# Sliding-window softmax: row maximum and sink exponential in the unit's PSUM bank, and an instruction plan with other durations

## The diff under test

In a unit, the row maximum goes to the first two columns of the unit's own PSUM bank instead of to SBUF, and the sinks' exponential to the next two. VectorE's subtraction of the sinks is gone: ScalarE computes the exponential of sink minus maximum in two activations, one for each head, with the maximum as bias, in place of one activation over both. The bank is handed on when VectorE has added the sums, and no longer when ScalarE has done the exponentials. The wait for the small buffer's old owner moves from the row maximum to the minimum behind it. In the scheduler, durations, lags between engines, transfer rates and the cost of a table load are replaced, and ScalarE's first table is taken as loaded; so the order of all engines, the buffers and the banks can come out otherwise.

```diff
-    return 0.19 + 0.093 * ap + n / 1200.0
+    return 0.175 + 0.07 * ap + n / 1200.0
...
-    return 0.19 + n * 0.0017
+    return 0.19 + n * 0.0019
+
+
+LAG = {("pe", "act"): 0.3, ("pe", "dve"): 0.31, ("pe", "pool"): 0.3, ("pe", "sp"): 0.3,
+       ("act", "pe"): 0.22, ("act", "act"): 0.16, ("act", "dve"): 0.13, ("act", "pool"): 0.2, ("act", "sp"): 0.1,
+       ("dve", "pe"): 0.22, ("dve", "act"): 0.13, ("dve", "dve"): 0.16, ("dve", "pool"): 0.2, ("dve", "sp"): 0.1,
+       ("pool", "pe"): 0.18, ("pool", "act"): 0.12, ("pool", "dve"): 0.2, ("pool", "pool"): 0.18, ("pool", "sp"): 0.1,
+       ("sp", "pe"): 0.15, ("sp", "act"): 0.12, ("sp", "dve"): 0.15, ("sp", "pool"): 0.15, ("sp", "sp"): 0.1}
+ISSUE = {"pe": 0.0, "act": 0.06, "dve": 0.06, "pool": 0.03, "sp": 0.0}
+
+
+def lag(a, e):
+    return LAG.get((a.eng, e), 0.12)
 
...
-        ld.op = self.op("pool", kind, ld, 1.0, gate, [ld.old], lag=0.5,
+        ld.op = self.op("pool", kind, ld, 0.57 if kind == "load_gu" else 0.76, gate, [ld.old], lag=0.5,
...
-        ld.op = self.op("pool", kind, ld, 1.0, [self.fw_loads[3].op], [ld.old], lag=0.3, nbytes=128 * 4096)
+        ld.op = self.op("pool", kind, ld, 0.57, [self.fw_loads[3].op], [ld.old], lag=0.3, nbytes=128 * 4096)
...
         o = self.op("dve", "s_top", s, t_dve(256), [o], [bank, sm])
-        o = self.op("dve", "s_min", s, 0.1, [o, self.sink], [sm])
-        o = self.op("dve", "s_sink", s, 0.1, [o], [sm])
-        o = self.op("act", "exp", s, 2 * (t_act(128, 1) + 0.1) + 0.25, [o], [bank, e, sm], table="exp")
-        r = self.op("dve", "s_total", s, 0.1, [o], [sm])
+        o = self.op("dve", "s_min", s, 0.16, [o, self.sink], [sm])
+        o = self.op("act", "exp", s, 1.15, [o], [bank, e, sm], table="exp")
+        r = self.op("dve", "s_total", s, 0.16, [o], [bank, sm])
         r = self.op("dve", "s_over", s, 0.18, [r], [sm])
...
-        o = self.op("sp", "xpose", s, 0.8, [o], [pm, pt], xpose=True)
-        s.op = self.op("pool", "mask", s, 2 * t_pool(256), [o, self.masks], [pt], lag=2.5)
+        o = self.op("sp", "xpose", s, 1.2, [o], [pm, pt], xpose=True)
+        s.op = self.op("pool", "mask", s, 1.32, [o, self.masks], [pt], lag=2.5)
...
-        x_free, table, left = 0.0, "", len(self.ops)
+        x_free, table, left = 0.0, TABLE["sqrt"], len(self.ops)
...
-                        o.ready = max(o.ready, a.fin + (0.06 if a.eng == o.eng else 0.12) + o.lag)
+                        o.ready = max(o.ready, a.fin + lag(a, o.eng) + o.lag)
...
-                ends = sorted(0.0 if c is None else max(x.fin for x in c.ops) + 0.12 for c in h.ring.held if c is None or c.left == 0)
+                ends = sorted(0.0 if c is None else max(x.fin + lag(x, o.eng) for x in c.ops) for c in h.ring.held if c is None or c.left == 0)
...
-                    length += 1.35
+                    length += 1.45
...
-            free[e] = best + length
+            free[e] = best + length - ISSUE[e]
             if o.xpose:
-                x_free = max(x_free, best + 1.0) + 0.9
-                o.fin = x_free + 2.0
...
-                dma[e] = max(dma[e], best + 1.5) + o.nbytes / 140e3
-                o.fin = dma[e] + 1.5
+                dma[e] = max(dma[e], best + 1.5) + o.nbytes / 164e3
+                o.fin = dma[e] + 0.8
...
-                o.fin = best + length + (0.2 if e == "pe" else 0.0)
+                o.fin = best + length
...
-            free = {"k": k_copied, "v": v_copied, "q": q_copied, "u": u_gelu, "g": v_sq, "bd": pool_out, "score": exp_done,
+            free = {"k": k_copied, "v": v_copied, "q": q_copied, "u": u_gelu, "g": v_sq, "bd": pool_out, "score": s_sum,
...
             def m_bank(s):
@@ -1702,13 +1713,18 @@
                 sv = smb[:, s.slot2, :]
                 ie = s.slots[0]
                 p = s.prevs[1]
+                sc = s.mix.l * 8 + s.gi * 4 + s.ty * 2
+                q.wait_ge(cvec_in, 0)
                 q.wait_ge(s_max, s)
                 if p is not None:
                     eb_free(q, p)
                 for i in range(2):
                     e.activation(out=Eb[:, ie, i, 0:128], in_=half(s, 1)[:, i, :], func=AF.Exp,
                                  bias=sv[:, 2 + i:3 + i], scale=1.0, accum_out=sv[:, 6 + i:7 + i])
-                e.activation(out=sv[:, 8:10], in_=sv[:, 4:6], func=AF.Exp).then_inc(exp_done.sem, exp_done.tick(s))
+                for i in range(2):
+                    ins = e.activation(out=gb(s)[:, 2 + i:3 + i], in_=cvec[:, 62 + sc + i:63 + sc + i], func=AF.Exp,
+                                       bias=sv[:, 2 + i:3 + i], scale=1.0)
+                ins.then_inc(exp_done.sem, exp_done.tick(s))
 
...
             def s_top(s):
+                q.wait_ge(s_step, (s, 1 if s.b == OWNB else 0))
+                e.tensor_reduce(out=gb(s)[:, 0:2], in_=half(s, 1), axis=AX.X, op=ALU.max, negate=True).then_inc(
+                    s_step.sem, s_step.tick((s, 2)))
+
+            def s_min(s):
                 p = s.prevs[0]
-                q.wait_ge(s_step, (s, 1 if s.b == OWNB else 0))
-                if p is not None:
-                    q.wait_ge(p_normed, p)
-                e.tensor_reduce(out=smb[:, s.slot2, 0:2], in_=half(s, 1), axis=AX.X, op=ALU.max, negate=True).then_inc(
-                    s_step.sem, s_step.tick((s, 2)))
-
-            def s_min(s):
                 sv = smb[:, s.slot2, :]
                 sc = s.mix.l * 8 + s.gi * 4 + s.ty * 2
                 q.wait_ge(s_step, (s, 2))
                 q.wait_ge(sink_set, 0)
-                e.tensor_tensor(out=sv[:, 2:4], in0=sv[:, 0:2], in1=nsink[:, sc:sc + 2], op=ALU.min).then_inc(
-                    s_step.sem, s_step.tick((s, 3)))
-
-            def s_sink(s):
-                sv = smb[:, s.slot2, :]
-                sc = s.mix.l * 8 + s.gi * 4 + s.ty * 2
-                q.wait_ge(s_step, (s, 3))
-                e.tensor_tensor(out=sv[:, 4:6], in0=sv[:, 2:4], in1=nsink[:, sc:sc + 2], op=ALU.subtract).then_inc(
+                if p is not None:
+                    q.wait_ge(p_normed, p)
+                e.tensor_tensor(out=sv[:, 2:4], in0=gb(s)[:, 0:2], in1=nsink[:, sc:sc + 2], op=ALU.min).then_inc(
                     s_max.sem, s_max.tick(s))
 
             def s_total(s):
                 sv = smb[:, s.slot2, :]
                 q.wait_ge(exp_done, s)
-                e.tensor_tensor(out=sv[:, 10:12], in0=sv[:, 6:8], in1=sv[:, 8:10], op=ALU.add).then_inc(s_sum.sem, s_sum.tick(s))
+                e.tensor_tensor(out=sv[:, 10:12], in0=gb(s)[:, 2:4], in1=sv[:, 6:8], op=ALU.add).then_inc(s_sum.sem, s_sum.tick(s))
 
```

More of the change, by code:

```diff
@@ L381, in norm_tile @@
         for k in range(5 if tail else 8):
-            h.op = self.op("dve", "scale", (h, k), t_dve(n), [o, copied, h.op], [bank])
+            h.op = self.op("dve", "scale", (h, k), t_dve(n) + 0.055, [o, copied, h.op], [bank])
             nm.steps["scale", ti, k] = h.op
@@ L602, in g_tile @@
             o = self.op("act", "vgelu", s, t_act(256), [s.op], [bank, s.up], table="gelu")
-            s.op = self.op("act", "vsquare", s, t_act(256) + 0.1, [o, last and last.up], [bank, s.up])
+            s.op = self.op("act", "vsquare", s, t_act(256), [o, last and last.up], [bank, s.up])
             steps.append(s)
@@ L608, in g_tile @@
         for s in steps:
-            s.op = self.op("dve", "vnorm", s, t_dve(256) * 1.2, [g.op, self.vng], [s.up])
+            s.op = self.op("dve", "vnorm", s, 0.6, [g.op, self.vng], [s.up])
         g.prev = s.op
@@ L634, in p_tile @@
             for h in range(2):
-                d = self.op("dve", "pdiff", (s, h), t_dve(no) * 1.3, [o, old and old.bd_op], [(ea, eb)[h]])
+                d = self.op("dve", "pdiff", (s, h), t_dve(no) * 1.12, [o, old and old.bd_op], [(ea, eb)[h]])
                 if o0 <= OWNB < a1:
@@ L844, in schedule @@
                 if not (table in HAS_TANH if o.table == "tanh" else table == TABLE[o.table]):
-                    length += 1.35
+                    length += 1.45
                     table = TABLE[o.table]
             o.start = best
-            free[e] = best + length
+            free[e] = best + length - ISSUE[e]
             if o.xpose:
-                x_free = max(x_free, best + 1.0) + 0.9
-                o.fin = x_free + 2.0
+                x_free = max(x_free, best + 1.0) + 0.5
+                o.fin = x_free + 1.6
             elif o.nbytes:
-                dma[e] = max(dma[e], best + 1.5) + o.nbytes / 140e3
-                o.fin = dma[e] + 1.5
+                dma[e] = max(dma[e], best + 1.5) + o.nbytes / 164e3
+                o.fin = dma[e] + 0.8
             else:
-                o.fin = best + length + (0.2 if e == "pe" else 0.0)
+                o.fin = best + length
             for h in o.holds:
@@ L1939, in s_top @@
             def s_top(s):
-                p = s.prevs[0]
                 q.wait_ge(s_step, (s, 1 if s.b == OWNB else 0))
-                if p is not None:
-                    q.wait_ge(p_normed, p)
```

(5 more changed lines are left out.)

## The program it belongs to

```python
def reference(x, ...):
    for l in range(2):
        x = x + 0.5 * swiglu(rms_norm(x), ...)      # 1024 -> 2816 -> 1024
        z = rms_norm(x) @ w_in[l]                   # 1536 columns: q k v | u v | pool
        y = concat(sliding_window_attention(q, k, v, attn_sinks[l]),
                   chunked_spatial_gating(...), multiscale_pool(...))
        x = x + y @ w_out[l]
        x = x + 0.5 * swiglu(rms_norm(x), ...)
    return rms_norm(x)

def sliding_window_attention(q, k, v, sinks):       # blocks and window of 128, 8 heads
    ...
    m = jnp.maximum(jnp.max(scores, axis=-1, keepdims=True), sink)
    p = jnp.exp(scores - m)
    p = p / (jnp.sum(p, axis=-1, keepdims=True) + jnp.exp(sink - m))
    ...
```

## The kernel as it stood

| | |
|---|---|
| time, median of 3 (lowest to highest) | 2376.47 us (2374.76 to 2378.37) |
| the profiled execution's own time | 2375.28 us |
| its span, slowest core (all cores) | 2373.7 us (2357.6 to 2373.7) |
| busy: PE / DVE / ACT / POOL | 97% / 62% / 37% / 44% |
| granted TensorE clock, by core | 0.993 to 0.995 |

### One profiled run, no edit

How to read it: one execution, slowest core, us unless ns; L and a number is a source line. 1 busy time by engine, 2 the same in 40 slices (tenths; PEclk the granted TensorE clock), 3 DMA queues, 4 the chain that set the end, 5 groups by cost and what they waited for, 6 DMA issues and landing times.

```text
span 2373.7 us, 44193 instructions; the slowest of 8 cores (2357.6 to 2373.7 us)
## 1 busy us (share of the span) xinstructions
PE 2292.6 (97%) x13349; PEld 1213.2 (51%) x13349; DVE 1482.1 (62%) x2890; ACT 870.1 (37%) x1930; POOL 1051.3 (44%) x1310
## 2 busy tenths in 40 slices
PE   6999999999999999899999999999999999999997
PEld 3566666555555445454455445554454644544344
DVE  4633365876565774846664666657858479574666
ACT  4311155432155332333333333453324543233335
POOL 2200133663124563555545555335734166436663
PEclk9999999999999999999999999999999999999999
DMA  9544434444434445344443444444455355454554
GB/s 216 89 70 67 67 59 81 69 75 78 67 61 83 77 77 89 62 64 76 71 76 64 67 68 71 74 83 75 77 88 77 64 89 83 63 81 72 106 103 120
DMA packets 111590, 189.83 MB, mean 80 GB/s; under 512 B 44288, under 2 KB 78208, under 8 KB 110720
## 3 DMA queue, kind: packets, MB, share of 16 engines
q0 software_dynamic: 66640, 159.93, 42.1%
q1 hardware_dynamic: 44720, 27.08, 4.4%
HBM read 329.83 MB, written 8.39 MB: 142 GB/s over the span
## 4 chain that ended last, share of the span: by engine, by line
PE 88%; DMA 3%; DVE 3%; issue 2%; ACT 1%; POOL 1%; SPq 0%; DVEq 0%; POOLq 0%; ACTq 0%
PE PS L1285 35%; PE PS L1310 25%; PE PS L1317 14%; PE PS L1383 5%; PE PS L1455 5%; PE PS L1392 2%; DMA s_PTs<-s_Pm 2%; PE PS L1407 1%; DVE s_aT L1838 1%; DMA s_X<-xT 1%; PE PS L1421 1%; DMA s_FW<-wgu 0%; DVE s_QT L1801 0%; POOL s_accb L2150 0%; DVE s_X L1849 0%
## 5 line engine op out<-in xcount | busy, mean ns | idle before, releaser
L1285 PE MATMUL PS<-s_H,s_FW 128*128 128x512 bf16 (+2 forms) x5088 | 917.6, 336 | 3.6 <-DMA s_FW<-wgu 3.6
L1310 PE MATMUL PS<-s_aT,s_FW 128*128 128x512 bf16 (+3 forms) x3600 | 680.2, 344 | 4.1 <-DVE s_X L1849 3.8
L1285 PEld LDWEIGHTS PS<-s_H,s_FW 128*128 128x128 bf16 x5088 | 472.6, 98 | 410.8 <-issue 12.2
L1310 PEld LDWEIGHTS PS<-s_aT,s_FW 128*128 128x128 bf16 x3600 | 334.9, 98 | 312.1 <-issue 14.8
L1849 DVE SCALAR_TENSOR_TENSOR s_X<-PS,s_X 128x512 f32<-128x512 f32 (+3 forms) x656 | 380.6, 596 | 169.3 <-PE PS L1310 166.7
L1784 DVE TENSOR_TENSOR s_aT<-s_stm,PS 128x512 bf16<-128x512 f32 (+2 forms) x318 | 182.0, 573 | 184.2 <-PE PS L1285 177.9
L2070 POOL DMA_DIRECT2D s_FW<-wgu x176 | 99.7, 567 | 336.7 <-PE PS L1310 218.8
L2075 POOL DMA_DIRECT2D s_FW<-wdn x128 | 94.8, 740 | 340.5 <-PE PS L1285 234.7
L1589 ACT ACTIVATE s_sqb<-s_X 128x768 bf16<-128x768 f32 (+2 forms) x176 | 132.9, 775 | 245.3 <-DVE s_X L1849 118.2
L1536 ACT ACTIVATE s_stm<-PS 128x512 f32<-128x512 f32 (+1 forms) x198 | 111.2, 561 | 274.8 <-PE PS L1285 268.1
L1766 DVE SCALAR_TENSOR_TENSOR s_stm<-s_stm,PS 128x512 f32<-128x512 f32 (+1 forms) x198 | 126.8, 640 | 102.7 <-ACT s_stm L1536 101.4
(11 more groups left out here) (107 smaller groups left out, 2504.4 us busy)
## 6 DMA issues: line engine op xcount, KB each, us to landing
s_FW<-wgu POOLq DMA_DIRECT2D x176, 512.0 KB, 5.5
s_FW<-wdn POOLq DMA_DIRECT2D x64, 384.0 KB, 4.6
s_FW<-wdn POOLq DMA_DIRECT2D x64, 320.0 KB, 4.3
s_MW<-win POOLq DMA_DIRECT2D x24, 512.0 KB, 5.6
s_MW<-wout POOLq DMA_DIRECT2D x16, 512.0 KB, 5.5
s_X<-xT SPq DMA_DIRECT2D x5, 1536.0 KB, 16.1
out<-s_X SPq DMA_DIRECT2D x6, 768.0 KB, 4.7
out<-s_X SPq DMA_DIRECT2D x6, 512.0 KB, 3.5
```

Of the source, the lines that this page charges most:

```text
L1285: ins = e.matmul(fb(s)[:, 0:n], lhsT=FW[:, s.load.slot, o + k * 128:o + (k + 1) * 128], rhs=H[:, k, s.a0 * 128:s.a1 * 128], start=k == 0, ...
L1310: ins = e.matmul(fb(s)[:, 0:n], lhsT=FW[:, s.load.slot, w0 + j * 128:w0 + (j + 1) * 128], rhs=aT[:, j, l0:l0 + n], start=j == 0, stop=j == ...
```

## Forecast, written ahead of the run

TensorE, busy 97% of the span, was taken as the bound; 1 us from the shorter unit plus about 8 us from the new order made 9 us less, 2367.5 us, range 2348 to 2385.

## On the chip

Run time stayed within half a per cent, down by 0.39%.

The changed kernel takes 2368.39 us against 2376.47 us (medians of all 5 runs each); the ratio is 0.9961, with a 95% interval of 0.9943 to 0.9978, so it is faster by 0.2% to 0.6%.

A forecast was written before the change was run, and what follows sets the result against it.

The forecast's parts named there:

- TensorE is the bound and only its idle time can be won: Whole kernel: TensorE busy 97% of the span, multiplications the same before and after; only its idle time can change.
- A quarter to a third of 28 us of waits: Mixers and three SwiGLU runs: better durations and lags let the scheduler fill gaps with other matmuls, winning about 8 us.
- the four waits that made up the 28.0 us: TensorE waits: ScalarE's copies at products of sums 11.4 and 6.3 us, value matmul for masks 6.7, score matmul's bank 3.6.
- the waits won would be spread over mixers and products: The 28.0 us within reach lie inside the mixers and the three SwiGLU runs that form products of sums.
- The shorter unit worth 1 us directly: Mixer units: chain shorter by some tenths of a microsecond at best; engines have slack, so 1 us won.
- VectorE 31 us less, ScalarE 27 us more: Units: VectorE loses a 242 ns subtraction, 30.9 us in all; ScalarE gets two exponentials for one, about 27 us more.
- The way to the other side: New order puts mixer units behind transposes or copies behind exponentials: second stretch like 800 us, near 2387 us; slower 0.23.

## Looking back

### Why the prediction came out right, and for which reason

The time, 2368.4 us for 2367.5 us forecast, was right; the reason given for most of it was not.

- **Main cause.** In the kernel before, at about 985 us, VectorE's first sum of token halves was held behind GpSimd's products of elements on six of eight cores: 9.2 us instead of the 1.2 us it takes undisturbed. It is an input of TensorE's products of sums in the fourth SwiGLU run. TensorE idled 1.94 + 4.16 = 6.1 us for it and ran the matmuls behind it at a granted clock of 0.50, the lower of its two levels (1.2 GHz): four of them took 1.87 us instead of 1.03. From the first to the last of these products the median core took 473.9 us, the two cores that were not held 466.4 us. In the changed kernel the sums stand about 15 us earlier, nothing is held, and the part takes 466.3 us on the median core. By the means of the eight cores that is 6.1 of the 6.8 us by which the traced execution became shorter; the two cores that had not been held did not gain (2359.0 us on average before, 2360.6 after). One added wait of GpSimd for that sum, with all else as before, won 6.1 us (2368.7 against 2374.8 us, ratio 0.9971, 0.9948 to 0.9995) of the 9.3 us that the change won (2375.6 to 2366.3 us). Of the remaining 3 us no single cause was found. Nor is this the only way to the same time: with the new units planned by the old durations the kernel took 2367.7 us, although the sum was still held 5.3 us on five cores and cost TensorE 3.5 us there.
- **That TensorE is the bound and only its idle time can be won:** right in the main. But its busy time fell too, from 2292.6 to 2287.8 us on the slowest cores with the same matmuls, 4.8 of the 10.9 us between those two spans. The forecast had put that at nothing. The lower clock behind the held sum is part of it, 2.5 us by an estimate from granted clocks of 0.50 and 0.61 over 5.6 us of matmuls.
- **A quarter to a third of 28 us of waits, 8 us, won by durations and lags nearer to the measured ones:** the size was right by chance, the mechanism was wrong. On the slowest cores the four waits that made up the 28.0 us are 25.3 us after the change (11.4 became 9.6, 6.3 became 2.7, 6.7 became 10.9 and 3.6 became 2.1). With the new units planned by the old durations the kernel took 2367.7 us, no different from the changed one's 2366.3; with the old units planned by the new durations it took 2372.1 against 2375.1 us, ratio 0.9997 (0.9983 to 1.0011). So the new durations were neither needed nor enough. In the changed kernel what mattered most is where its order put four VectorE sums, and the plan has no notion of one engine held by another: neither set of durations shows it the cost.
- **That the waits won would be spread over mixers and products:** wrong for the greater part. The value matmul's wait for the masks, one of the four, grew from 6.7 to 10.9 us. The 6.3 us for ScalarE's copy held the 4.2 us of this event, under the name of the engine that came last: ScalarE had waited for VectorE.
- **The shorter unit worth 1 us directly:** not contradicted. The new units at the old order took 2370.5 against 2374.8 us, and with the added wait as well 2371.9 against 2376.9 us; the added wait alone had won as much, so on top of it they add nothing that can be measured. It was not seen that unit and order hang together: the new order with the old units was no faster than before (2377.2 against 2374.8 us, ratio 1.0005), although its token sum was not held. The reordering wins the 7.6 us at the products of sums; the shorter unit is what keeps the reordered mixers from giving them back.
- **VectorE 31 us less, ScalarE 27 us more:** mis-sized for VectorE, 65.4 us less busy time on the slowest cores. The minimum fell from a mean of 356 to 153 ns and the sum of a unit from 280 to 155 ns, 132 times each, which had been left out; 8.0 us are the held token sum itself (busy time counts overlapping instructions once, so the parts come to more than 65.4 us). ScalarE's was 59.5 - 26.8 = 32.7 us. How much of the time hangs on this was not measured apart from the shorter unit as a whole.
- **The way to the other side,** a new order that turns up a stretch of idle time like the one from 800 to 1000 us: it did not come about, but the old units at the new order show that a reordering can cost the mixers as much as was won.

### What to carry to other kernels

Compare the cores of one run before looking for a cause in the program: the same order took 466 us on two cores and 474 us on six, and the first instruction whose length differed between them led to the answer. Where a wait is put down to an engine, follow it one step back: the 4.2 us named ScalarE, and the cause was a VectorE instruction stretched from 1.2 to 9.2 us. When a change moves both operations and their order, run each alone at the other's old state: here the new order with the old operations was no gain at all, and one extra wait of GpSimd, without either, brought two thirds of it. And follow a cost that vanishes from one stretch into the next: with the new units planned by the old durations the held sum cost TensorE 3.5 us just before the products of sums, where a look at the products alone (467.2 us) did not show it.

### What the runs showed of the hardware that was not expected

A VectorE instruction with both inputs in SBUF is held by GpSimd's products, and not only over one. In the order of before, the same sum took two lengths, 9.2 us or 1.7 us, both 0.56 to 0.57 us after the start of the GpSimd product ahead of it. With the new units at that order it took 9.6 or 2.1 us, 0.21 and 0.08 us after that start; with the new units planned by the old durations 5.3 or 2.0 us, both 0.73 us after it. Where GpSimd's next product waited for the sum, it took 1.2 us. With the sums of the changed kernel put back late, it began 0.14 to 1.22 us after the start of a product and was let in after that one on all eight cores. The Trainium skill, "SBUF — State Buffer", section "Who interferes with whom", says that a VectorE instruction with two SBUF inputs contends with a GpSimd instruction that reads SBUF. The traces agree: 9.2 us for a sum of 1.2 us. They also show VectorE passed over for a whole chain of GpSimd instructions. What decides between the two lengths stays open.

The same shows in the small operations. Before, the minimum read maximum and sinks from SBUF (count: duration in ns, least/median/most):

```profile
L1952 DVE TENSOR_TENSOR s_smb<-s_smb,s_nsink x132: 141/161/2642, 356.3 to 2023.3; 128x2 f32<-128x2 f32 x132
```

The longest of them lies over a chain of GpSimd's products and ends when the last of the chain does:

```profile
1981.68 0.67 POOL L2226 TENSOR_TENSOR s_PTs<-s_PTs,s_masks 128x256 bf16<-128x256 bf16 x1
1982.22 2.64 DVE L1952 TENSOR_TENSOR s_smb<-s_smb,s_nsink 128x2 f32<-128x2 f32 x1
1982.31 0.66 POOL L2227 TENSOR_TENSOR s_PTs<-s_PTs,s_masks 128x256 bf16<-128x256 bf16 x1
1982.93 0.66 POOL L2226 TENSOR_TENSOR s_PTs<-s_PTs,s_masks 128x256 bf16<-128x256 bf16 x1
1983.56 0.66 POOL L2227 TENSOR_TENSOR s_PTs<-s_PTs,s_masks 128x256 bf16<-128x256 bf16 x1
1984.18 0.66 POOL L2236 TENSOR_TENSOR s_H<-s_tgb,s_GUT 128x256 bf16<-128x256 f32 x1
```

On this core 48 of the 132 minima took over 200 ns, and every one of the 48 began while GpSimd was busy; of the 84 shorter ones 25 did. After the change, with the maximum in PSUM:

```profile
L1968 DVE TENSOR_TENSOR s_smb<-PS,s_nsink x132: 140/151/160, 357.0 to 2009.2; 128x2 f32<-128x2 f32 x132
```

The median hardly moves, 161 and 151 ns; what is gone is the tail, up to 2642 ns for two elements a partition. The reciprocal of the same size, with one input in SBUF, had no tail in the kernel before either:

```profile
L1970 DVE RECIPROCAL s_smb<-s_smb x132: 146/165/168, 359.4 to 2025.8; 128x2 f32<-128x2 f32 x132
```

The same section of the Trainium skill says that VectorE instructions with at most one SBUF input (outside the 2-port modes) do not contend with GpSimd; the longest of the 132 minima is now 160 ns, which agrees.
